# A 3-slot bias ring and 4 KB rows for the adaLN weights, group-norm calls in other attention steps, the slot matrix ahead of the overflow operations, and the next layer's broadcasts ahead of the overflow branch

## What was changed

- `ada_w`: a unit's load now takes 4 of the 8 row blocks and 1024 columns (4 KB rows) instead of all 8 and 512 columns (2 KB rows). Two units together make two 512-column results, in two banks; `rows` does both once the second unit is through. The bias ring has three slots.
- Attention loop: the stages of the last group norm on VectorE stand one step later in layer 0, and ScalarE's squares stand one step behind the VectorE stage that they read; the copy out of PSUM stays at step 4.
- `route`: the matmul of the ranks goes ahead of the one of the counts; `one_hot` is made from the slots without the overflow term; then come the overflow operations, `slot_of` and the flags.
- End of layer 0's experts: the four broadcasts for layer 1 (with VectorE's part) stand ahead of the overflow branch instead of behind it.

```diff
--- before.py
+++ after.py
@@ -155,7 +155,7 @@
         slot_base = sb("slot_base", [P, 2, N_EXPERTS])
         slot_of = sb("slot_of", [P, 2, NT], mybir.dt.uint32)
         gates = sb("gates", [P, 2, NT])
-        ada_bias = sb("ada_bias", [P, 2, 512])
+        ada_bias = sb("ada_bias", [P, 3, 512])
         gate_rows = sb("gate_rows", [P, 2, 2, 512])
         flags = sb("flags", [1, 16], mybir.dt.int32)
         over_rows = sb("over_rows", [P, 5, N_EXPERTS])
@@ -277,7 +277,7 @@
         s_small = sem("s_small")
         s_uq = sem("s_uq")
         s_wslot = [sem(f"s_wslot{j}") for j in range(N_WSLOT)]
-        s_bias = [sem(f"s_bias{j}") for j in range(2)]
+        s_bias = [sem(f"s_bias{j}") for j in range(3)]
         s_normw = sem("s_normw")
         s_gu = [[sem(f"s_gu{j}_{b}") for b in range(2)] for j in range(3)]
         s_dn = [sem(f"s_dn{j}") for j in range(3)]
@@ -412,7 +412,8 @@
 
 
         MODULATE_AT = [(5, 7, 9, 14), (2, 4, 6, 8)]
-        NORM_AT = [[(1, 0, 3), (4, 1, 0), (5, 1, 1), (7, 1, 2), (10, 1, 3)],
+        NORM_IN_AT = 4
+        NORM_AT = [[(1, 0, 3), (5, 1, 0), (6, 1, 1), (8, 1, 2), (11, 1, 3)],
                    [(1, 0, 0), (2, 0, 1), (4, 0, 2), (5, 0, 3)]]
         N_COND, N_X, N_CONST = 3, 2, 6
         N_SMALL = 4
@@ -491,21 +492,23 @@
                 if u[0] == "ada":
                     a, j = u[2], u[3]
                     q, half = MOD_UNITS[j]
-                    col = (a * 3 + (1, 0, 2)[q]) * D + half * 512
-                    src = dram["ada_w"][l].rearrange("(p k) n -> p k n", k=KD)[:, :, col:col + 512]
+                    col0 = (a * 3 + (1, 0, 2)[q]) * D
+                    col = col0 + half * 512
+                    src = dram["ada_w"][l].rearrange("(p k) n -> p k n", k=KD)[:, 4 * half:4 * half + 4, col0:col0 + D]
                     b = ada_at(l, a, j)
-                    if b >= 2:
-                        sp.wait_ge(s_ada_rows, b - 1)
+                    if b >= 3:
+                        sp.wait_ge(s_ada_rows, b - 2)
                     elif b == 0:
                         sp.wait_ge(s_bias_zero, 1)
-                    sp.dma_start(ada_bias[0:2, b % 2, :],
-                                 dram["ada_b"][l:l + 1, col:col + 512].to_broadcast([2, 512])).then_inc(s_bias[b % 2], 16)
+                    sp.dma_start(ada_bias[0:2, b % 3, :],
+                                 dram["ada_b"][l:l + 1, col:col + 512].to_broadcast([2, 512])).then_inc(s_bias[b % 3], 16)
                 elif u[0] == "in":
                     c0, w = UNIT_COLS[u[2]]
                     src = dram["w_in"][l].rearrange("(p k) n -> p k n", k=KD)[:, :, c0:c0 + w]
                 else:
                     src = dram["w_out"][l].rearrange("(k p) n -> p k n", p=P)[:, :, u[2] * 512:u[2] * 512 + 512]
-                sp.dma_start(unit_view(n), src).then_inc(s_wslot[slot], 16)
+                dst = wring[:, slot, :].rearrange("p (k n) -> p k n", k=4) if u[0] == "ada" else unit_view(n)
+                sp.dma_start(dst, src).then_inc(s_wslot[slot], 16)
 
             def load_norm_w(l, a):
 
@@ -682,16 +685,14 @@
                 n = ada_at(l, a, u)
 
                 w_wait(pe, unit_at[("ada", l, a, u)])
-                w = unit_view(unit_at[("ada", l, a, u)])
-                if a and u < 4:
-                    pe.wait_ge(s_ada_rows, n)
-                elif n >= 2:
-                    pe.wait_ge(s_ada_rows, n - 1)
-                for step in range(2):
+                w = wring[:, slot_at[unit_at[("ada", l, a, u)]][0], :].rearrange("p (k n) -> p k n", k=4)
+                ks = u % 2
+                if n - ks > 0:
+                    pe.wait_ge(s_ada_rows, n - ks)
+                for half in range(2):
                     for strip in range(4):
-                        k = 2 * strip + step
-                        last = T.matmul(ps[32 * strip:32 * strip + 32, 6 if a and u < 4 else n % 2, :], c_pad[:, k, :], w[:, k, :],
-                                        start=(step == 0), stop=(step == 1),
+                        last = T.matmul(ps[32 * strip:32 * strip + 32, (6 if a and u < 4 else 0) + half, :], c_pad[:, 4 * ks + strip, :],
+                                        w[:, strip, half * 512:(half + 1) * 512], start=(ks == 0), stop=(ks == 1),
                                         tile_position=(0, 32 * strip))
                 last.then_inc(s_ada_part, 1)
 
@@ -1055,9 +1056,9 @@
                 T.matmul(ps[:, 4, 64:64 + N_EXPERTS * n], tri[:, :], chosen[:, 0:N_EXPERTS * n], start=True, stop=False)
                 pe.wait_ge(s_group, 2 * l + 2)
                 upto = chosen[:, N_EXPERTS * n:2 * N_EXPERTS * n]
-                T.matmul(ps[:, 5, 96:96 + N_EXPERTS], ones_mean[:, :], upto[:, tok16(n - 1)], start=True, stop=True).then_inc(s_count_ps, 1)
                 T.matmul(ps[:, 4, 64 + N_EXPERTS:64 + N_EXPERTS * n], ones_mean[:, :], upto[:, 0:N_EXPERTS * (n - 1)],
                          start=False, stop=True).then_inc(s_rank_ps, 1)
+                T.matmul(ps[:, 5, 96:96 + N_EXPERTS], ones_mean[:, :], upto[:, tok16(n - 1)], start=True, stop=True).then_inc(s_count_ps, 1)
 
             def experts(l):
 
@@ -1225,8 +1226,13 @@
                 down(N_GROUPS - 1, WHOLE, 3)
                 pe.drain().then_inc(s_dn_used, waiting["dn"])
                 waiting["dn"] = 0
+                if l + 1 < DEPTH:
+                    for u in range(4):
+                        broadcast(l + 1, 0, u)
                 over = pe.value_load(flags[0:1, 4:5], min_val=0, max_val=1)
                 with pe.If(over > 0):
+                    if l + 1 < DEPTH:
+                        pe.wait_ge(s_mod, mod_at[(l + 1, 0, 4, 0)])
                     for j in range(OVER_BLOCKS[l]):
                         n = sum(OVER_BLOCKS[:l]) + j
                         pe.wait_ge(s_over_in, 64 * (n + 1))
@@ -1258,9 +1264,6 @@
             def combine(l):
 
                 pe.wait_ge(s_over_sb, 5 * sum(OVER_BLOCKS[:l + 1]))
-                if l + 1 < DEPTH:
-                    for u in range(4):
-                        broadcast(l + 1, 0, u)
                 pe.wait_ge(s_y, PER * N_GROUPS * (l + 1))
                 for t in range(NQ[l]):
                     i = before(l, NQ) + t
@@ -1545,10 +1548,10 @@
                         copy_pT(i - 1)
                     if i >= 3 and ATTN[l][i - 3][1] == HEADS - 1:
                         copy_values(ATTN[l][i - 3][0])
-                    if (i, 1, 0) in NORM_AT[l]:
+                    if i == NORM_IN_AT and RET_PASSES[l] == 2:
                         groupnorm_in(l, 1)
                     for tile in range(2):
-                        if (i, RET_PASSES[l] - 1, tile) in NORM_AT[l]:
+                        if (i - 1, RET_PASSES[l] - 1, tile) in NORM_AT[l]:
                             groupnorm_sq(l, RET_PASSES[l] - 1, [tile])
                 copy_pT(len(ATTN[l]) - 1)
                 copy_values(NQ[l] - 1)
@@ -1728,13 +1731,16 @@
                 ins.then_inc(s_dve, 1)
                 dve.wait_ge(s_dve, steps[0])
 
-            def rows(l, a, u):
-
-                n = ada_at(l, a, u)
-                dve.wait_ge(s_ada_part, n + 1)
-                dve.wait_ge(s_bias[n % 2], 16 * (n // 2 + 1))
-                V.tensor_tensor(mod_rows(l, a, u), ps[:, 6 if a and u < 4 else n % 2, :], ada_bias[:, n % 2, :],
-                                ALU.add).then_inc(s_ada_rows, 1)
+            def rows(l, a, second):
+
+                if second % 2 == 0:
+                    return
+                for u in (second - 1, second):
+                    n = ada_at(l, a, u)
+                    dve.wait_ge(s_ada_part, ada_at(l, a, second) + 1)
+                    dve.wait_ge(s_bias[n % 3], 16 * (n // 3 + 1))
+                    V.tensor_tensor(mod_rows(l, a, u), ps[:, (6 if a and u < 4 else 0) + n % 2, :], ada_bias[:, n % 3, :],
+                                    ALU.add).then_inc(s_ada_rows, 1)
 
             def bcast(l, a, u):
                 q, half = MOD_UNITS[u]
@@ -2048,6 +2054,26 @@
                 def each(v):
                     return v.rearrange("p (t n) -> p t n", t=1).to_broadcast([P, n, N_EXPERTS])
 
+                dve.wait_ge(s_rank_ps, l + 1)
+                got = ps[:, 4, 64:64 + N_EXPERTS * n].rearrange("p (t e) -> p t e", t=n)
+                place, high, over = take([n, N_EXPERTS]), take([n, N_EXPERTS]), take([n, N_EXPERTS])
+                V.scalar_tensor_tensor(out=place, in0=got, scalar=float(CONV_W), in1=each(slot_base[:, 0, :]),
+                                       op0=ALU.mult, op1=ALU.add)
+                V.tensor_scalar(high, got, HALF / CONV_W, float(HALF), ALU.is_ge, ALU.mult)
+                chain(V.tensor_scalar(over, got, P / CONV_W, None, ALU.is_ge))
+                chain(V.tensor_tensor(place, place, high, ALU.add))
+                own = take([2, n * N_EXPERTS])
+                near, far, picked = take([2 * n]), take([2 * n]), take([2 * n])
+
```

(44 more changed lines are left out.)

## The program it belongs to

```python
for l in range(2):                       # latent x: 256 x 1024, context xc: 256 x 1024, f32
    mod_l = silu(c) @ ada_w[l] + ada_b[l]        # 6 x 1024 columns: shift, scale, gate, twice
    mod_c = silu(c_ctx) @ ada_w[l] + ada_b[l]
    h = modulate(rmsnorm(x, norm1_w[l]), sh1, sc1)
    # one projection, three head groups: conv | retention (group norm per head) | latent attention
    x = x + g1 * (concat(conv(h), retention(h), mla(h)) @ w_out[l])
    h = modulate(rmsnorm(x, norm2_w[l]), sh2, sc2)
    # router: the best of 4 groups, then the best 2 of its 4 experts; 16 experts in all
    x = x + g2 * sum_e gates[:, e] * ((silu(h @ w_gate[e]) * (h @ w_up[e])) @ w_down[e])
    # xc takes the same path in layer 0 only (in layer 1 just its keys, values and state are used)
return rmsnorm(x, final_norm_w)
```

## Baseline

| | |
|---|---|
| median of 3 runs | 1113.15 us (1107.86 to 1116.03) |
| profiled execution, its own time | 1109.58 us |
| span of its trace | 1107.8 us |
| busy PE / DVE / ACT / POOL | 949.3 / 364.5 / 220.4 / 107.9 us |
| mean granted TensorE clock | 0.93 of full speed |
| chain that ended last | PE 70%, DVE 9%, DMA 8%, issue 5%, ACT 3% |
| DMA | 245.16 MB, mean 221 GB/s |

### Its profile

How to read it: one execution, slowest core, us unless ns; L and a number is a source line. 1 busy time by engine, 2 the same in 40 slices (tenths; PEclk the granted TensorE clock), 3 DMA queues, 4 the chain that set the end, 5 groups by cost and what they waited for, 6 DMA issues and landing times.

```text
span 1107.8 us, 10951 instructions
## 1 busy us (share of the span) xinstructions
PE 949.3 (86%) x4142; PEld 474.5 (43%) x4142; DVE 364.5 (33%) x756; ACT 220.4 (20%) x470; POOL 107.9 (10%) x196
## 2 busy tenths in 40 slices
PE   3899999877888997899998979999868886998883
PEld 0455555444343346533333326765533454333221
DVE  1510178246652225121111127019245233111012
ACT  0210112335431012001111113132443121010011
POOL 1100000104310002100000021010004002000001
PEclk9899999878999996999999989999868988999997
DMA  8922579100572539578999672327008648689983
GB/s 313 381 78 76 186 286 406 46 1 1 198 278 95 186 135 398 211 244 308 358 360 412 230 284 77 129 66 264 14 0 297 254 173 321 228 305 356 417 348 133
DMA packets 84418, 245.16 MB, mean 221 GB/s; under 512 B 6736, under 2 KB 17616, under 8 KB 80000
## 3 DMA queue, kind: packets, MB, share of 16 engines
q1 hardware_dynamic: 72688, 203.21, 49.7%
q0 software_dynamic: 7776, 28.32, 6.8%
q10 hardware_dynamic: 3888, 12.72, 2.9%
HBM read 212.25 MB, written 31.98 MB: 220 GB/s over the span
## 4 chain that ended last, share of the span: by engine, by line
PE 70%; DVE 9%; DMA 8%; issue 5%; ACT 3%; SPq 2%; POOL 1%; PEldq 0%; DVEq 0%; ACTq 0%; POOLq 0%; PEld 0%
PE ps L753 16%; PE ps L1119 14%; PE ps L1167 7%; DMA wring<-in_ada_w 5%; PE ps L1031 5%; PE ps L733 4%; PE ps L705 3%; PE ps L693 3%; PE ps L1081 2%; PE ps L1095 2%; SPq L523 2%; DMA tail_buf<-in_moe_w_down 2%; PE ps L832 1%; PE ps L1275 1%; PE ps L968 1%
## 5 line engine op out<-in xcount | busy, mean ns | idle before, releaser
L753 PE MATMUL ps<-wring,hT_buf 128*128 128x384 f32 (+3 forms) x576 | 176.0, 465 | 0.0
L1119 PE MATMUL ps<-wring,hT_buf 128*64 128x512 f32 x352 | 160.9, 619 | 4.8 <-DMA mla_buf<-in_moe_w_up 4.3
L753 PEld LDWEIGHTS ps<-wring,hT_buf 128*128 128x128 f32 x576 | 107.0, 191 | 67.5 <-issue 5.9
L1119 PE MATMUL ps<-dec_buf,hT_buf 128*64 128x512 f32 x192 | 91.7, 624 | 6.0 <-DVE hT_buf L2109 2.6
L1119 PE MATMUL ps<-mla_buf,hT_buf 128*64 128x512 f32 x176 | 82.8, 610 | 0.4 <-issue 0.4
L2109 DVE COPY hT_buf<-ps 128x512 f32<-128x512 f32 x48 | 33.2, 691 | 139.2 <-PE ps L1095 118.1
L693 PE MATMUL ps<-wring,c_pad 128*32 128x512 f32 x384 | 50.7, 652 | 23.0 <-DMA wring<-in_ada_w 22.9
L1119 PEld LDWEIGHTS ps<-wring,hT_buf 128*64 128x64 f32 x352 | 44.3, 141 | 46.5 <-issue 43.9
L1832 DVE SCALAR_TENSOR_TENSOR work<-work,conv_vec 128x512 f32<-128x512 f32 (+1 forms) x120 | 63.8, 610 | 0.0
L1031 PE MATMUL ps<-wring,hT_buf 128*128 128x512 f32 x144 | 63.8, 592 | 0.0
L1167 PE MATMUL ps<-wring,work 128*64 128x512 f32 x184 | 49.2, 609 | 0.8 <-DVEq L2150 0.8
(11 more groups left out here) (242 smaller groups left out, 1204.8 us busy)
## 6 DMA issues: line engine op xcount, KB each, us to landing
wring<-in_ada_w SPq DMA_DIRECT2D x24, 2048.0 KB, 8.7
wring<-in_moe_w_down SPq DMA_DIRECT2D x15, 1024.0 KB, 13.9
tokens<-slots POOLq DMA_DIRECT2D x30, 512.0 KB, 6.7
wring<-in_moe_w_gate SPq DMA_DIRECT2D x28, 512.0 KB, 8.4
wring<-in_moe_w_up SPq DMA_DIRECT2D x28, 512.0 KB, 9.2
tail_buf<-in_moe_w_down SPq DMA_DIRECT2D x14, 1024.0 KB, 14.7
wring<-in_w_in SPq DMA_DIRECT2D x8, 1536.0 KB, 12.0
slots<-work ACTq DMA_DIRECT2D x24, 512.0 KB, 6.7
```

Source lines behind the costliest of these rows:

```text
L753: last = T.matmul(ps[:, 4 + j % 2, cols], hT[:, k, tok(t)], w[:, k, cols], start=(k == 0), stop=(k == KD - 1))
L1119: last = T.matmul(ps[half, i % 2, :].rearrange("p (u n) -> p u n", u=2), slot_hT[:, v, kk, half], gu_of(l, pair, e)[:, :, kk, :], start=(k ...
```

## Forecast, written ahead of the run

The prediction took TensorE to bound the kernel nearly everywhere (70% of the chain), so only what stands between matmuls can be saved. Its terms, 3.1 + 4.5 + 1.8 = 9.4 us, gave 1104 us, range 1096 to 1113.

## On the chip

Change in run time: -0.69%.

The changed kernel took 1104.63 us (median of 7 runs, 1101.3 to 1107.17) against 1112.88 us (7 runs, 1107.86 to 1117.33) for the kernel before. The ratio is 0.9931, 95% interval [0.9906, 0.9956]: 7.7 us faster, between 4.9 and 10.5. Single executions of either kernel scatter by 6 to 9 us, and the two profiled ones lie close together: 1109.58 us before (span 1107.8), 1107.17 us after (span 1105.3). So the spans of the two traces show 2.5 us of the gain, and single stages have to be read, in several traces where possible.

A forecast was written before the change was run, and what follows sets the result against it.

The forecast's parts named there:

- layer 0's attention: Attention loop of layer 0: centred values ready one step later, so ScalarE's squares no longer delay the next exponential; 3 us.
- Routing: Between counts and slot matrix: overflow operations and cast leave the path; first tile starts 1.8 us earlier in layer 0, 1.3 in layer 1.
- Attention: Attention loops: ScalarE's wait for centred values and squares no longer precede the next exponential; 3 us layer 0, 1.5 us layer 1.
- Layer 1's attention: Attention loop of layer 1: centred values ready one step later for ScalarE's squares; 1.5 us saved.
- Weights: adaLN loads: 7% less transfer time, 1.5 us over five loads in layer 0's output projection; 1 us at start, pairing returns 0.7.
- Broadcasts: End of layer 0's experts: broadcasts start earlier, but the branch then stands behind them and the combine still waits; 0 us.
- The way to the other side: VectorE's branch behind its broadcasts releases gate diagonals and combine late, later scatters delay second tiles; 3 to 5 us each, 1116 us.

## Afterwards

### Why the prediction was right, and where its steps missed

The kernel became 7.7 us faster (ratio 0.9931 [0.9906, 0.9956]) for two main reasons, of about equal weight. VectorE's chain in the routing is shorter, so TensorE starts each layer's first expert tile earlier, by 3.1 us in both layers together; and the attention loops lose waits between VectorE, ScalarE and TensorE, worth some 4 us. With only the attention and adaLN parts the kernel took 0.9953 of the time before [0.9918, 0.9988], with only the routing order and the broadcasts 0.9959 [0.9926, 0.9991]. The forecast was 1104 us by a sum of 9.4 us; 1104.63 us were measured. That they agree so closely is in part luck: the terms of layer 0's attention and of the weights were too high, and that of layer 1 was too low. The terms, one by one, by eight traces (the kernels before and after, four with one part put back, two with only half of the parts):

- **Routing, 3.1 us forecast: right.** The forecast took the six overflow operations, two more on their result and the cast out of the path to the slot matrix. From the first routing matmul to the first gather matmul the three traces with the old order have 5.2, 5.4 and 5.7 us in layer 0 and 4.2, 4.5 and 4.5 in layer 1; the five with the new order have 3.3 to 3.9 and 3.2. That is 1.8 and 1.3 us. The scatter that starts later delayed nothing: in layer 0's experts TensorE waits for no token load in any of the eight.
- **Attention, 4.5 us forecast: about the size, but its mechanism was half of it.** The forecast said that one step later the centred values would be ready for ScalarE's squares. They are not quite: in the kernel before ScalarE waited 4.4 us in all for them in layer 0 and 6.0 us in layer 1, in the changed one 3.1 and 2.9 us. The forecast also left out that the exponential that VectorE needs now stands ahead of that wait; in layer 1 VectorE waited 2.4 us or more for exponentials with the old steps and 0.9 with the new, in layer 0 the traces show no such fall (2.5 us before, 1.8 to 2.7 in the five traces with the new steps). In layer 0 the old steps gave 62.9 to 64.3 us and the new ones 61.0 to 62.4, with one trace at 65.9 whose granted clock was 0.87 there, against 0.92 to 0.94. That is 1.4 us by the means of all, and TensorE's idle time fell by 1.0 us, from 12.4 to 11.4; the forecast had 3.
- **Layer 1's attention, 1.5 us of these: too little.** TensorE's idle time there is 10.7 us with neither part, 9.0 and 9.3 with only the group-norm steps or only the paired adaLN rows, 7.6 to 8.0 with both. The step that failed is that pairing the rows was priced as a small cost at the start only. In the loop it halves the times that VectorE, which works in order, waits for an adaLN matmul: four waits of 11.9 us in all before, two of 4.2 us after. The stage itself fell from 49.2 to 43.8 us in the two profiled executions, but 2.4 us of that is not waiting: it is the granted clock, 0.85 before and 0.91 after. Two more traces with both parts had 0.85 and took 46.1 and 47.0 us.
- **What came back in layer 1 was not foreseen.** In the changed kernel 3.4 of those 5.4 us were given back at once: VectorE waited 2.4 us for the norm weights, whose load is issued behind the attention, and TensorE, idle for 2.5 us, then ran its first projection matmuls at a granted clock of 0.57 instead of 1.00, so that the projection took 29.4 instead of 27.7 us. Another trace with both parts shows the same; in the two with the longer attention there was neither that wait nor the slow stretch. From the start of that attention to the end of the projection either attention part alone gives 80.8 and 81.6 us, both together 80.5 to 81.6, none 83.5 and 84.0. The gain is 2.6 us whichever is in.
- **Weights, 1.8 us forecast: too much.** The forecast took 7% off the queue's time for a MB, from rows of a stretch that had other traffic too, and counted five loads in layer 0's output projection. There the queue's time fell from 44.7 to 43.3 us for a MB, 3%. Four steps from one adaLN unit to the next took 42.7, 43.1 and 44.6 us with 2 KB rows and 42.1 to 43.1 with 4 KB rows, by the means 0.9 us less; and the chain has four such loads, as the fifth is hidden by the projection's matmuls. At the start no gain shows: 66.1 to 68.1 us with 4 KB rows, 66.8, 67.8 and 72.1 without. The Trainium skill, DMA: Bandwidth & Descriptors, Specifications, puts the smallest transfer for full rate at 512 B, by which the row length would change nothing here; the traces show it nearly so.
- **Broadcasts, 0 forecast: right in the kernel's time, wrong in the way.** The forecast had the combine start at the same time, since the branch would stand behind the broadcasts. It started 4.6 us earlier after the last down matmul (12.6 instead of 17.2 us): the broadcasts took 7.9 us instead of 10.5, and TensorE stood still for 4.7 us in all instead of 6.8. But the combine then took 16.6 instead of 13.9 us. Either way the first matmuls behind the branch run at a granted clock of 0.50. With the broadcasts alone put back the two stages came to the same 29.1 us, and the kernel to a ratio of 0.9930, against 0.9931 with them moved. The Trainium skill, TensorE: Matmul & The Clock Gate, Part 1, says that the clock is low by default and that activity lifts it; the traces agree, with 0.50 behind the gap and 1.00 later in the combine.
- **The way to the other side** (VectorE's branch behind its broadcasts releases the gate diagonals late) is there in part, but through TensorE's branch: the last broadcast ended at 649.2 us, VectorE was through its branch at 650.3, and ScalarE could start on the diagonals at 652.3, when TensorE's side of the branch released it. It cost less than the 3 to 5 us that were feared, because TensorE stood still even longer before: 6.8 us against 4.4.

```profile
646.96 3.75 PE L705 MATMUL ps<-tokens,sel 128*128 128x512 f32 x4 [6.79 <-issue]
```

is the broadcasts' start in the timeline of the kernel before, and in the changed kernel

```profile
652.33 1.86 ACT L1666 ACTIVATE work<-ident,gates 128x128 f32<-128x128 f32 x6 [10.26 <-PEq L1262]
...
653.59 3.75 PE L1278 MATMUL ps<-tokens,work 128*128 128x512 f32 x4 [4.38 <-ACT work L1666]
```

are the gate diagonals, released by TensorE's sequencer, and the combine that waits for them.

The stages add up to 3.1 + 1.4 + 2.6 + 0.9 = 8.0 us, and the move of the broadcasts to somewhere between 0 and 1.9. This agrees with 7.7 us, but it is no proof of each term: the parts put back one at a time cost 0.24, 0.25, 0.37 and -0.01 percent (group-norm steps, adaLN part, routing, broadcasts), where each ratio, that of the changed kernel too, has an interval of 0.2 to 0.3 percent to either side, so that no single cost is clear of the noise. The two halves are.

Layer 0's experts took 186.8 us in the one trace of the kernel before and 186.3 to 190.6 in the seven others, and 2.3 us there are why the pair of traces showed only 2.5 us of the gain. The clock goes with it. All seven have a gap of 2.6 to 2.9 us without a releaser, where the kernel before has 0.5. In the five with 189.0 to 190.6 us the matmuls behind the gap ran at half clock, in the two with 186.3 and 186.7 us at full clock. The window just behind the gap, first in the changed kernel, then with the routing order put back:

```profile
563.60:569.90 6.30, 5.92 (x18) 2.85 (x20) 1.72 (x3) 0.00 (x0) 1.57 (x3) 0.50 0.97 393
```

```profile
564.30:570.60 6.30, 5.45 (x28) 2.57 (x30) 1.71 (x3) 0.46 (x1) 1.59 (x3) 1.00 0.98 402
```

The slow stretch goes with no part of the change: it is there with either half alone, and missing with the routing order or the broadcasts put back. Why the gap is shorter in the kernel before, of which there is one trace, stays open.

### What to carry to other kernels

A wait that can't be taken away may still be put behind the instruction that somebody else needs: the squares still wait 1.4 to 1.7 us each time, and VectorE's wait for exponentials in layer 1 fell to 0.9 us. Count how often an engine that works in order has to meet another one, not only how long its operations take; doing two small results at one meeting was worth as much as the reordering, some 1.5 us of TensorE's idle time each in layer 1. Follow a gain to the next thing that is issued after it: here a load issued at the end of the attention and the clock behind a longer gap took back 3.4 of 5.4 us. And read a stage's idle time beside its length when the clock changes: 43.8 and 47.0 us of the same stage had 7.7 and 8.0 us of idle time.

### What was not expected of the hardware

- The half-clock stretch behind a standstill does not go away with the work that is moved out of it. In the stage windows of the changed kernel's layer 1, from the broadcasts ahead of the output projection on:

```profile
858.00:867.00 9.00, 5.35 (x25) 2.26 (x21) 2.67 (x4) 1.26 (x3) 0.00 (x0) 1.00 1.01 402
867.00:871.00 4.00, 4.00 (x6) 1.74 (x7) 0.00 (x0) 0.10 (x1) 0.00 (x0) 0.57 0.82 235
871.00:877.00 6.00, 6.00 (x16) 2.65 (x15) 1.10 (x2) 0.00 (x0) 0.00 (x0) 1.00 0.56 210
```

  Behind a gap of 2.5 us just ahead of 867 us the granted clock was 0.57, and the projection took 1.7 us more; in the kernel before, with a gap of 0.8 us there, the clock stayed at 1.00. The length of the gap alone does not decide it: in layer 0's experts a gap of 2.6 to 2.9 us was followed by 0.50 in five traces and by 1.00 in two with 2.6 us.
- A branch that is not taken cost TensorE 6.3 to 6.8 us between its last down matmul and the next matmul in the three traces in which a matmul stands directly behind it. With broadcasts ahead of the branch it took TensorE 3.1 us from the last of them until its side released ScalarE, where VectorE and ScalarE each passed their own branch in about 1 us. The Trainium skill, Runtime: NRT & Kernel Launch, Instruction fetch mechanics, says that a taken branch out of the fetched window waits for a fetch of its target; no run here separated such a fetch from the rest of TensorE's stop.
- Halving the number of DMA packets of the adaLN weights changed the queue's time for a MB by 3%, 44.7 to 43.3 us.
